# Expert weights of a two-block transformer: three of twelve 2 MB units loaded as two halves

## Chip, cores and metric

The kernel runs on one core of a Trainium2 chip. The metric is the device time in microseconds (us); three runs of the kernel before gave 2185.52, 2185.83 and 2186.62 us, median 2185.83. PE is the matrix engine, DVE, ACT and POOL are the vector, scalar and GpSimd engines, SP is the engine that issues nearly all DMA transfers, which run on 16 DMA engines.

## What is computed

Two transformer blocks over 256 tokens of width 1024, in 32-bit floats. Each ends in a mixture of experts: 16 experts with 2 per token in the first block, 32 with 4 per token in the second. All weights are read once from HBM, and the experts' are by far the most: 16 x 12 MB and 32 x 12 MB of some 720 MB.

```python
def grouped_moe(x, w_router, b_router, w_gate, w_up, w_down):
    ...
    for e in range(N_EXPERTS):
        h = jax.nn.silu(t @ w_gate[e]) * (t @ w_up[e])
        y = y + gate_dense[:, e:e + 1].astype(t.dtype) * (h @ w_down[e])
```

The second block's experts have one fused gate and up matrix (1024 x 2048) with biases and clamps, and a down matrix (1024 x 1024).

## The kernel before, in words

The program runs in phases: attention of the first block (phase a), the first expert loop (`m1`), the mixers of the second block (phase b), the second expert loop (`m2`), and a final norm. In an expert loop the tokens are cut into blocks of 64 rows of one expert; a table made on the chip says which expert each block uses. In the traced run there are 16 blocks in `m1` and 32 in `m2`.

The weights of a block are six units of 2 MB, 128 partitions of 16 KB each. In `m1` units 0 and 1 are the gate matrix, 2 and 3 the up matrix, 4 and 5 the down matrix, each unit half of the rows (`moe_units`). In `m2` units 0 to 3 are quarters of the fused matrix, 4 and 5 halves of the down matrix. A source row group `(p k)` puts 4 (down, and all of `m1`) or 2 (fused) neighbouring rows in one partition, so the 16 KB of a partition are contiguous in HBM.

`ring` has six slots (`SLOTS`), one for each unit (`PLACE`). SP loads block 0 as earlier phases free the slots (line 1295). In the loop (lines 1302 to 1306) it reads the table, and for each unit waits until PE has used that slot in the block before (semaphore `m1_used` or `m2_used`, one count per unit), and issues the next transfer; it counts up `m1_full0` to `m2_full5` when all of it has landed. PE's loop (`blocks`, line 919) does for block i: scatter of the block before (L833), gather of the tokens (L796), turning of the hidden values (L842), in `m2` the biases (L808), units 4 and 5 of block i (`product`, L816), turning of the put matrix (L847), then units 0 to 3 of block i+1 (L816 in `m1`, `both_products` L826 in `m2`). It waits for each unit's `full` count just before its products. SP's transfers all go down one queue in the order 0 to 5.

In `m1` the loop is cut in two after 7 blocks (`SPLIT`): between the halves PE does products for phase b (`context_rk`, L777). ACT and DVE wait on the `used` counts too, to read the finished sums from PSUM (L1589, L1598, L2234, L2237, L2248).

Outside the loops PE's work sets the pace; in phase a the `ada_w` units (`ada_units`, issued at L1284) are 2 MB each too, but cut as 128 partitions x 2 rows of 2048 floats from a wider matrix.

Of the kernel before, what the change touches and what calls it, by code (L numbers as in the profile page):

```python
# [21 lines left out]
SLOTS = 6  # L22
# [3 lines left out]
FF = 1024  # L26
# [81 lines left out]
def two_block_kernel(nc, a, consts, bias_rows, mod_rows, out):  # L108

    with ExitStack() as ctx:  # L110
# [150 lines left out]
        units_a, UA = [], {}  # L261
# [63 lines left out]
        def moe_slot(m, j):  # L325
            return part(m, j, 2, 2048) if m == "m2" and j < 4 else part(m, j, 4, 1024)

# [69 lines left out]
        def _(pe):  # L397
# [383 lines left out]
            def moe(m, src):  # L781
# [6 lines left out]
                full = [S(f"{m}_full{j}") for j in range(SLOTS)]  # L788
# [22 lines left out]
                def product(dst, chunks, j):  # L811

                    for k in range(4):
                        kk = 4 * (j % 2) + k
                        for f in range(2):
                            i = mm(dst[half[f], :], chunks[kk], weights[j][:, k, f * 512:(f + 1) * 512],  # L816
                                   start=(kk == 0), stop=(kk == KC - 1))
                    i.then_inc(S(f"{m}_used"), 1)

                def both_products(chunks, j):  # L820

                    for w, dst in ((0, G), (1, U)):
                        for k in range(2):
                            for f in range(2):
                                at = w * FF + f * 512
                                i = mm(dst[half[f], :], chunks[2 * j + k], weights[j][:, k, at:at + 512],  # L826
                                       start=False, stop=(j == 3 and k == 1))
                    i.then_inc(S(f"{m}_used"), 1)
# [25 lines left out]
                def up(j):  # L854
                    if biased:
                        both_products(token_chunks, j)
                    else:
                        product((G, U)[j // 2], token_chunks, j)
# [10 lines left out]
                pe.nop().then_inc(S(f"{m}_used"), SLOTS)  # L869
# [29 lines left out]
                pe.wait_ge(full[0], 16)  # L899
                up(0)  # L900
# [10 lines left out]
                for j in (1, 2, 3):  # L911
                    pe.wait_ge(full[j], 16)
                    up(j)
# [3 lines left out]
                def blocks(lo, hi):  # L917

                    with pe.Fori(lo, hi) as i:
# [13 lines left out]
                        for j in (4, 5):  # L933
                            pe.wait_ge(full[j], 16 * i + 16)
                            product(DN, hid_chunks, j)
# [3 lines left out]
                        for j in range(4):  # L939
                            pe.wait_ge(full[j], 16 * i + 32)  # L940
                            up(j)
# [19 lines left out]
                for j in (4, 5):  # L961
                    pe.wait_ge(full[j], 16 * n)
                    product(DN, hid_chunks, j)
# [308 lines left out]
        def _(sp):  # L1272
# [17 lines left out]
            def experts(m):  # L1290

                E, NB = MOE[m]
                for j, src in enumerate(moe_units(m, 0)):
                    sp.wait_ge(*unit_done[BEFORE[m][j]])
                    sp.dma_start(moe_slot(m, j), src).then_inc(S(f"{m}_full{j}"), 16)
# [6 lines left out]
                with sp.Fori(1, n) as i:  # L1302
                    e = sp.value_load(table[0:1, bass.ds(i, 1)], min_val=0, max_val=E - 1)
                    for j, src in enumerate(moe_units(m, e)):
                        sp.wait_ge(S(f"{m}_used"), SLOTS * i + j + 1)
                        sp.dma_start(moe_slot(m, j), src).then_inc(S(f"{m}_full{j}"), 16)
                return [(S(f"{m}_used"), SLOTS * n + j + 1) for j in range(SLOTS)]
# [117 lines left out]
        def _(act):  # L1425
# [148 lines left out]
            def moe(m):  # L1574
# [12 lines left out]
                def activated(i):  # L1587
                    if m == "m1":
                        act.wait_ge(S(f"{m}_used"), SLOTS * i + 8)  # L1589
# [7 lines left out]
                def down_out(i):  # L1597
                    act.wait_ge(S(f"{m}_used"), SLOTS * i + 12)  # L1598
# [199 lines left out]
        def _(dve):  # L1798
# [346 lines left out]
            def moe(m):  # L2145
# [85 lines left out]
                def hidden(i):  # L2231
                    if m == "m1":
                        dve.wait_ge(S(f"{m}_act"), i + 1)
                        dve.wait_ge(S(f"{m}_used"), SLOTS * i + 10)  # L2234
                        tt(hid_lined, natural(act_g), natural(U[:, :]), ALU.mult).then_inc(S(f"{m}_hid"), 1)  # L2235
                    else:
                        dve.wait_ge(S("m2_used"), SLOTS * i + 10)  # L2237
# [9 lines left out]
                def down_out(i):  # L2247
                    dve.wait_ge(S(f"{m}_used"), SLOTS * i + 12)  # L2248
# [305 lines left out]
```

## Time and profile before

| | |
|---|---|
| runs | 2185.52, 2185.83, 2186.62 us; median 2185.83 |
| profiled execution | one more execution; the page gives its span, 2183.7 us from the first to the last instruction |
| PE busy | 2099.9 us, 96% of the span |
| DMA | 720.54 MB, mean 330 GB/s |
| granted PE clock | mean 0.998 |
| `m1` | first unit used at 228.55 us, last products of the blocks end at 692.66 us |
| `m2` | first unit used at 1245.02 us, last products of the blocks end at 2172.4 us |

Busy PE is not the same as a PE that sets the time: a product's record lasts until its modelled end, and short idle times sum up. The DMA share is the mean over 16 engines; 1.01 is full. A transfer's "us to landing" runs from its issue by SP until the last of its 16 parts is in, and so has the queue ahead of it in it.

### The profile page before, as it was taken

The numbers are of one execution on the slowest core, as the hardware profiler recorded it, in microseconds if no ns is written. First come the engines' busy times: TensorE is split into PE (matmuls) and PEld (weight loads), VectorE is DVE, ScalarE is ACT, GpSimd is POOL, SyncE is SP. The second block draws the span as 40 slices with busy tenths as digits, with TensorE's granted clock in tenths as the row PEclk, the third lists the DMA queues.
The fourth block names the chain that finished last, engine by engine and source line by source line (L and its number), as shares of the span: only waits on it lengthen the run. The fifth ranks groups of instructions, "written<-read, shape, count | busy, mean of one in ns | idle before, by whom it ended". The sixth has DMA issues, their size and how long they took to land.

```text
span 2183.7 us, 23084 instructions
## 1 busy us (share of the span) xinstructions
PE 2099.9 (96%) x9051; PEld 906.0 (41%) x9054; DVE 482.6 (22%) x1086; ACT 318.0 (15%) x487; POOL 42.0 (2%) x67
## 2 busy tenths in 40 slices
PE   8999999999999999999999999999999999999997
PEld 6745333343324465555465433333333333333332
DVE  0235211101113411001042422222221222222212
ACT  1521111000001142211032111111110011111000
POOL 2000000000000000000000000000000000000000
PEclk9999999999999999999999999999999999999999
DMA  9773999999999323225244299999999999999997
GB/s 371 282 274 141 394 429 428 429 410 429 428 428 401 116 77 109 87 89 193 87 188 151 106 429 428 429 428 428 429 429 428 429 428 428 429 428 429 429 429 296
DMA packets 83290, 720.54 MB, mean 330 GB/s; under 512 B 6411, under 2 KB 11776, under 8 KB 42640
## 3 DMA queue, kind: packets, MB, share of 16 engines
q1 hardware_dynamic: 80864, 713.76, 78.9%
q0 software_dynamic: 2384, 6.21, 0.9%
q8 instruction: 28, 0.46, 0.1%
q14 instruction: 14, 0.11, 0.0%
HBM read 718.87 MB, written 1.08 MB: 330 GB/s over the span
## 4 chain that ended last, share of the span: by engine, by line
PE 58%; DMA 37%; DVE 3%; ACT 1%; issue 1%; POOL 0%; SPq 0%; ACTq 0%; DVEq 0%
DMA ring<-in_exp_w_gu 27%; PE bank L816 11%; DMA ring<-in_w_up 10%; PE bank L436 10%; PE bank L826 10%; PE bank L466 3%; PE bank L528 3%; PE bank L1062 3%; PE bank L453 3%; PE bank L1073 3%; PE bank L833 1%; PE bank L796 1%; PE bank L547 1%; PE bank L808 1%; PE bank L1198 1%
## 5 line engine op out<-in xcount | busy, mean ns | idle before, releaser
L816 PE MATMUL bank<-ring,pool 128*64 128x512 f32 x2560 | 567.4, 595 | 18.3 <-DMA ring<-in_w_up 15.7
L826 PE MATMUL bank<-ring,pool 128*64 128x512 f32 x2048 | 451.8, 595 | 23.9 <-DMA ring<-in_exp_w_gu 23.9
L816 PEld LDWEIGHTS bank<-ring,pool 128*64 128x64 f32 x2560 | 176.5, 137 | 363.2 <-issue 329.1
L826 PEld LDWEIGHTS bank<-ring,pool 128*64 128x64 f32 x2048 | 141.6, 137 | 311.1 <-issue 253.6
L436 PE MATMUL bank<-ring,pool 128*128 128x512 f32 (+2 forms) x512 | 213.3, 576 | 1.3 <-issue 1.3
L436 PEld LDWEIGHTS bank<-ring,pool 128*128 128x128 f32 x512 | 96.9, 190 | 112.8 <-issue 105.8
L1595 ACT ACTIVATE pool<-pool 128x512 f32<-128x512 f32 x32 | 20.1, 630 | 741.4 <-DVE pool L2238 741.4
L2238 DVE TENSOR_SCALAR pool<-bank 128x512 f32<-128x512 f32 x32 | 22.1, 691 | 418.1 <-PE bank L826 418.1
L1438 ACT ACTIVATE pool<-bank 128x512 f32<-128x512 f32 (+1 forms) x104 | 60.4, 580 | 324.4 <-PE bank L1125 63.9
L833 PE MATMUL bank<-pool,junk 64*128 64x512 f32 x400 | 99.4, 615 | 2.6 <-ACT pool L1438 1.1
L796 PE MATMUL bank<-pool 128*64 128x512 f32 x384 | 93.0, 605 | 0.1
L466 PE MATMUL bank<-ring,pool 128*128 128x512 f32 x192 | 84.3, 594 | 1.4 <-ACTq L1440 1.4
L1585 ACT ACTIVATE pool<-bank 128x512 f32<-128x512 f32 x46 | 48.9, 1064 | 224.0 <-PE bank L796 224.0
L2235 DVE TENSOR_TENSOR pool<-pool,bank 128x512 f32<-128x512 f32 x16 | 16.7, 1044 | 229.5 <-PE bank L816 198.9
L2250 DVE TENSOR_TENSOR pool<-bank,pool 128x512 f32<-128x512 f32 x32 | 22.1, 691 | 203.4 <-PE bank L816 203.4
L833 PEld LDWEIGHTS bank<-pool,junk 64*128 64x128 f32 x400 | 34.5, 186 | 66.3 <-issue 63.1
L808 PE MATMUL bank<-pool,junk 32*64 32x512 f32 x256 | 61.8, 600 | 0.0
L528 PE MATMUL bank<-pool,ring 128*128 128x256 f32 x256 | 58.0, 388 | 1.1 <-DVEq L1856 1.1
L1073 PE MATMUL bank<-ring,pool 128*128 128x512 f32 x128 | 55.7, 593 | 0.8 <-issue 0.8
L453 PE MATMUL bank<-ring,pool 128*128 128x512 f32 x128 | 55.2, 593 | 0.8 <-ACTq L1440 0.8
L1062 PE MATMUL bank<-pool,ring 128*128 128x256 f32 x256 | 55.9, 379 | 0.0
L1339 POOL TENSOR_TENSOR root<-root,power 128x1 f32<-128x1 f32 (+2 forms) x20 | 17.9, 896 | 1914.3 <-DVE root L2517 944.3
(389 smaller groups left out, 1493.1 us busy)
## 6 DMA issues: line engine op xcount, KB each, us to landing
ring<-in_exp_w_gu SPq DMA_DIRECT2D x128, 2048.0 KB, 23.8
ring<-in_exp_w_down SPq DMA_DIRECT2D x64, 2048.0 KB, 20.0
ring<-in_w_gate SPq DMA_DIRECT2D x32, 2048.0 KB, 21.6
ring<-in_w_up SPq DMA_DIRECT2D x32, 2048.0 KB, 24.6
ring<-in_w_down SPq DMA_DIRECT2D x32, 2048.0 KB, 20.6
ring<-in_w_in SPq DMA_DIRECT2D x21, 2048.0 KB, 7.9
ring<-in_ada_w SPq DMA_DIRECT2D x12, 2048.0 KB, 19.1
ring<-in_w_out SPq DMA_DIRECT2D x4, 2048.0 KB, 7.6
```

The source lines that it names most:

```text
L436: i = mm(ps[:, 0:width], src[:, k, t * P:(t + 1) * P], w[:, k, 0:width], start=(k == 0), stop=(k == w.shape[1] - 1))
L453: i = mm(ps[t, f][:, :], srcT[:, kk, t * P:(t + 1) * P], w[:, k, f * 512:(f + 1) * 512], start=(kk == 0), stop=(kk == 4 * units - 1))
L466: i = mm(banks[tiles[name, t, f][0]][:, :], srcT[:, kk, t * P:(t + 1) * P], w[:, k, f * 512:(f + 1) * 512], start=(kk == 0), stop=(kk == K ...
L528: i = mm(ps[:, m * T:(m + 1) * T], w[:, k, (2 * mp_ + m) * P:(2 * mp_ + m + 1) * P], xT[:, k, :], start=(k == 0), stop=(k == KC - 1))
L796: i = mm(XG[half[f], :], pick[:, t, :], src[:, t, f * 512:(f + 1) * 512], start=(t == 0), stop=(t == TC - 1))
L808: i = mm(dst[half[f], :], this_expert, bgu_rows[:, at:at + 512], start=True, stop=False)
L816: i = mm(dst[half[f], :], chunks[kk], weights[j][:, k, f * 512:(f + 1) * 512], start=(kk == 0), stop=(kk == KC - 1))
L826: i = mm(dst[half[f], :], chunks[2 * j + k], weights[j][:, k, at:at + 512], start=False, stop=(j == 3 and k == 1))
L833: i = mm(Y[t, f][:, :], put[half[f], t * P:(t + 1) * P], y_slot[half[f], :], start=False, stop=last, skip_group_check=True)
L1062: i = mm(ps[:, c * T:(c + 1) * T], in_rows[:, j, k * P:(k + 1) * P], dec2[:, j, :], start=(j == 0), stop=(j == 3))
L1073: i = mm(ps[:, :], uT[h % 2][:, k, t * P:(t + 1) * P], w[:, k, :], start=(k == 0), stop=(k == KC - 1))
L1438: freed(af(dst, view(ps), func, scale=scale), name)
```

## The change

Each loop gets a table `PARTS` of how many transfers a unit is loaded in: two for unit 4 in `m1`, two for units 3 and 4 in `m2`. `share` cuts slot and source along the rows of a partition, so that each of the two transfers brings 128 partitions x 8 KB. The second transfer counts up a semaphore of its own (`m1_rest4`, `m2_rest3`, `m2_rest4`). PE waits for each half just before that half's products and counts `used` once per half; `both_products` does the gate and up products of one half before those of the other. SP waits for each half's own `used` count before it reloads that half. In `m1` the first or only transfers of the units use the semaphores of phase a again. All thresholds on `used` are restated for 7 and 8 counts per block. Hunks that only restate them are left out here.

```diff
--- before.py
+++ after.py
@@ -325,6 +325,30 @@
         def moe_slot(m, j):
             return part(m, j, 2, 2048) if m == "m2" and j < 4 else part(m, j, 4, 1024)
 
+        PARTS = {"m1": (1, 1, 1, 1, 2, 1), "m2": (1, 1, 1, 2, 2, 1)}
+
+        def arrived(m, j, c):
+
+            if c:
+                return S(f"{m}_rest{j}")
+            if m == "m1":
+                return S(f"a_full{PLACE[m][j]}")
+            return S(f"{m}_full{j}")
+
+        def arrivals(m, j, c, n):
+
+            before = len(range(PLACE[m][j], len(units_a), SLOTS)) if m == "m1" and c == 0 else 0
+            return 16 * before + 16 * n
+
+        def released(m, j, c=0):
+
+            return sum(PARTS[m][:j]) + c + 1
+
+        def share(m, j, c, w):
+
+            n = w.shape[1] // PARTS[m][j]
+            return w[:, c * n:(c + 1) * n, :]
+
         MOE = {"m1": (E1, NB1), "m2": (E2, NB2)}
         PLACE = {"a": (0, 1, 2, 3, 4, 5), "m1": (4, 5, 0, 1, 2, 3), "b": (4, 5, 0, 1), "m2": (3, 2, 5, 0, 1, 4)}
         BEFORE = {"a": {}, "m1": {j: ("a", len(units_a) - 6 + j) for j in range(SLOTS)},
@@ -808,24 +831,31 @@
                             i = mm(dst[half[f], :], this_expert, bgu_rows[:, at:at + 512], start=True, stop=False)
                     i.then_inc(S(f"{m}_biased"), 1)
 
-                def product(dst, chunks, j):
-
+                def product(dst, chunks, j, n):
+
+                    per = 4 // PARTS[m][j]
                     for k in range(4):
+                        if k % per == 0:
+                            pe.wait_ge(arrived(m, j, k // per), arrivals(m, j, k // per, n))
                         kk = 4 * (j % 2) + k
                         for f in range(2):
                             i = mm(dst[half[f], :], chunks[kk], weights[j][:, k, f * 512:(f + 1) * 512],
                                    start=(kk == 0), stop=(kk == KC - 1))
-                    i.then_inc(S(f"{m}_used"), 1)
-
-                def both_products(chunks, j):
-
-                    for w, dst in ((0, G), (1, U)):
-                        for k in range(2):
-                            for f in range(2):
-                                at = w * FF + f * 512
-                                i = mm(dst[half[f], :], chunks[2 * j + k], weights[j][:, k, at:at + 512],
-                                       start=False, stop=(j == 3 and k == 1))
-                    i.then_inc(S(f"{m}_used"), 1)
+                        if k % per == per - 1:
+                            i.then_inc(S(f"{m}_used"), 1)
+
+                def both_products(chunks, j, n):
+
+                    per = 2 // PARTS[m][j]
+                    for c in range(PARTS[m][j]):
+                        pe.wait_ge(arrived(m, j, c), arrivals(m, j, c, n))
+                        for w, dst in ((0, G), (1, U)):
+                            for k in range(per * c, per * (c + 1)):
+                                for f in range(2):
+                                    at = w * FF + f * 512
+                                    i = mm(dst[half[f], :], chunks[2 * j + k], weights[j][:, k, at:at + 512],
+                                           start=False, stop=(j == 3 and k == 1))
+                        i.then_inc(S(f"{m}_used"), 1)
 
                 def scatter(last=False):
                     for t in range(TC):
@@ -931,14 +959,12 @@
                         turn_gathered()
                         pe.wait_ge(S(f"{m}_hidT"), i + 1)
                         for j in (4, 5):
-                            pe.wait_ge(full[j], 16 * i + 16)
-                            product(DN, hid_chunks, j)
+                            product(DN, hid_chunks, j, i + 1)
                         pe.wait_ge(S(f"{m}_pick_g"), i + 1)
                         pe.wait_ge(S(f"{m}_xgT"), i + 2)
                         turn_put()
                         for j in range(4):
-                            pe.wait_ge(full[j], 16 * i + 32)
-                            up(j)
+                            up(j, i + 2)
 
                 if m == "m1":
                     blocks(0, SPLIT)
@@ -1292,7 +1317,8 @@
                 E, NB = MOE[m]
                 for j, src in enumerate(moe_units(m, 0)):
                     sp.wait_ge(*unit_done[BEFORE[m][j]])
-                    sp.dma_start(moe_slot(m, j), src).then_inc(S(f"{m}_full{j}"), 16)
+                    for c in range(PARTS[m][j]):
+                        sp.dma_start(share(m, j, c, moe_slot(m, j)), share(m, j, c, src)).then_inc(arrived(m, j, c), 16)
                 if m == "m1":
                     sp.wait_ge(S("nT_ready"), 4)
                     sp.wait_ge(S("m1_rows_made"), TC)
@@ -1302,9 +1328,10 @@
                 with sp.Fori(1, n) as i:
                     e = sp.value_load(table[0:1, bass.ds(i, 1)], min_val=0, max_val=E - 1)
                     for j, src in enumerate(moe_units(m, e)):
-                        sp.wait_ge(S(f"{m}_used"), SLOTS * i + j + 1)
-                        sp.dma_start(moe_slot(m, j), src).then_inc(S(f"{m}_full{j}"), 16)
-                return [(S(f"{m}_used"), SLOTS * n + j + 1) for j in range(SLOTS)]
+                        for c in range(PARTS[m][j]):
+                            sp.wait_ge(S(f"{m}_used"), sum(PARTS[m]) * i + released(m, j, c))
+                            sp.dma_start(share(m, j, c, moe_slot(m, j)), share(m, j, c, src)).then_inc(arrived(m, j, c), 16)
+                return [(S(f"{m}_used"), sum(PARTS[m]) * n + released(m, j, PARTS[m][j] - 1)) for j in range(SLOTS)]
 
 
             sp.dma_start(cst[:, 0:P], consts[:, 0:P]).then_inc(S("ld_ident"), 16)
@@ -1595,7 +1622,7 @@
                         af(act_g, gate_1, ACT.Sigmoid, scale=SWIGLU).then_inc(S(f"{m}_act"), 1)
 
                 def down_out(i):
-                    act.wait_ge(S(f"{m}_used"), SLOTS * i + 12)
+                    act.wait_ge(S(f"{m}_used"), sum(PARTS[m]) * (i + 2))
                     act.wait_ge(S(f"{m}_scattered"), i + 1)
                     act.activation(y_slot, DN[:, :], ACT.Copy).then_inc(S(f"{m}_y_slot"), 1)
 
@@ -2231,10 +2258,10 @@
                 def hidden(i):
                     if m == "m1":
                         dve.wait_ge(S(f"{m}_act"), i + 1)
-                        dve.wait_ge(S(f"{m}_used"), SLOTS * i + 10)
+                        dve.wait_ge(S(f"{m}_used"), sum(PARTS[m]) * (i + 1) + released(m, 3, PARTS[m][3] - 1))
                         tt(hid_lined, natural(act_g), natural(U[:, :]), ALU.mult).then_inc(S(f"{m}_hid"), 1)
                     else:
-                        dve.wait_ge(S("m2_used"), SLOTS * i + 10)
+                        dve.wait_ge(S("m2_used"), sum(PARTS[m]) * (i + 1) + released(m, 3, PARTS[m][3] - 1))
                         ts(gate_1, G[:, :], LIMIT, None, ALU.min).then_inc(S("m2_gate"), 1)
                         ts(up_1, U[:, :], LIMIT, -LIMIT, ALU.min, ALU.max).then_inc(S("m2_halves"), 1)
                         dve.wait_ge(S("m2_act"), i + 1)
```

PE, the second loop, end of the loop body: units 2 and 3 of the next block, before the change (`m2_full3`: first or only transfer of unit 3 landed; `m2_rest3`: its second). `x7` and `x3` are products that follow without a wait.

```order
L826 MATMUL bank<-ring,pool 64x512 [waits m2_full2]
L826 MATMUL bank<-ring,pool 64x512 x7
L826 MATMUL bank<-ring,pool 64x512 [waits m2_full3]
L826 MATMUL bank<-ring,pool 64x512 x7
L919 ISA
L919 COMPARE_AND_BRANCH
```

The same place of PE's program after the change:

```order
L856 MATMUL bank<-ring,pool 64x512 [waits m2_full2]
L856 MATMUL bank<-ring,pool 64x512 x7
L856 MATMUL bank<-ring,pool 64x512 [waits m2_full3]
L856 MATMUL bank<-ring,pool 64x512 x3
L856 MATMUL bank<-ring,pool 64x512 [waits m2_rest3]
L856 MATMUL bank<-ring,pool 64x512 x3
L947 ISA
L947 COMPARE_AND_BRANCH
```

The eight products of unit 3 stand as four and four, with a wait between them.

PE, the first loop, units 4 and 5, before (`a_full2`, `a_full3`: the semaphores of phase a that stand after the change for unit 4's first transfer and unit 5).

```order
L934 ISA [waits m1_hidT]
L816 MATMUL bank<-ring,pool 64x512 [waits m1_full4]
L816 MATMUL bank<-ring,pool 64x512 x7
L816 MATMUL bank<-ring,pool 64x512 [waits m1_full5]
L816 MATMUL bank<-ring,pool 64x512 x7
```

The same two units after the change:

```order
L839 ISA [waits m1_hidT]
L842 MATMUL bank<-ring,pool 64x512 [waits a_full2]
L842 MATMUL bank<-ring,pool 64x512 x3
L842 MATMUL bank<-ring,pool 64x512 [waits m1_rest4]
L842 MATMUL bank<-ring,pool 64x512 x3
L842 MATMUL bank<-ring,pool 64x512 [waits a_full3]
L842 MATMUL bank<-ring,pool 64x512 x7
```

Again the eight products of unit 4 are cut in two, and unit 5 is as before.

SP, the first loop, reload of units 3 to 5, before (`m1_used` is PE's count).

```order
L1306 DMA ring<-in_w_up 128x4096 [waits m1_used]
L1305 REGISTER_ALU
L1306 DMA ring<-in_w_down 128x4096 [waits m1_used]
L1305 REGISTER_ALU
L1306 DMA ring<-in_w_down 128x4096 [waits m1_used]
L1302 REGISTER_ALU
```

The same reloads after the change:

```order
L1333 DMA ring<-in_w_up 128x4096 [waits m1_used]
L1332 REGISTER_ALU
L1333 DMA ring<-in_w_down 128x2048 [waits m1_used]
L1332 REGISTER_ALU
L1333 ISA [waits m1_used]
L1333 DMA ring<-in_w_down 128x2048
L1332 REGISTER_ALU
L1333 DMA ring<-in_w_down 128x4096 [waits m1_used]
L1328 REGISTER_ALU
```

Unit 4 is two transfers of half the size, each with a wait of its own, and nothing has changed places.

## Rows read from the trace of the kernel before

**Rows 1.** The page, gigabytes per second in 40 slices of the span.

```profile
GB/s 371 282 274 141 394 429 428 429 410 429 428 428 401 116 77 109 87 89 193 87 188 151 106 429 428 429 428 428 429 429 428 429 428 428 429 428 429 429 429 296
```

**Rows 2.** The chain that ended last, second loop: start us, us, what.

```profile
1514.67 25.49 DMA ring<-in_exp_w_gu
...
2131.36 25.48 DMA ring<-in_exp_w_gu
```

**Rows 3.** Table of stretches; after each engine: PEclk, DMA share, GB/s.

```profile
300.00:440.00 140.00, 128.05 (x588) 41.99 (x586) 17.86 (x39) 15.77 (x18) 0.00 (x0) 1.00 1.01 428
1500.00:2150.00 650.00, 627.15 (x2882) 205.94 (x2880) 141.31 (x290) 64.32 (x65) 0.00 (x0) 1.00 1.01 428
```

**Rows 4.** The chain, first blocks of the second loop.

```profile
1303.02 13.88 PE bank L826 x64
...
1331.11 13.88 PE bank L826 x64
```

**Rows 5.** Table of stretches, start of the second loop.

```profile
1252.30:1253.30 1.00, 1.00 (x8) 0.33 (x6) 0.85 (x5) 0.58 (x1) 0.00 (x0) 1.00 0.00 0
1256.00:1276.00 20.00, 20.00 (x95) 6.66 (x92) 5.81 (x11) 2.98 (x3) 0.00 (x0) 1.00 1.01 431
```

**Rows 6.** Line 1284, first and fourth of four transfers: issue, and time to landing.

```profile
L1284 SPq DMA_DIRECT2D ring<-in_ada_w x1: 367/367/367, 56.6 to 56.6; - x1
DMA to landing us min/median/max: 14.4/14.4/14.4
...
L1284 SPq DMA_DIRECT2D ring<-in_ada_w x1: 368/368/368, 61.8 to 61.8; - x1
DMA to landing us min/median/max: 24.1/24.1/24.1
```

**Rows 7.** Table of stretches, while those transfers land.

```profile
76.00:81.00 5.00, 5.00 (x25) 4.40 (x24) 0.96 (x1) 3.83 (x4) 0.00 (x0) 1.00 1.02 421
```

**Rows 8.** Line 1306 over the whole span: transfers issued, and time to landing.

```profile
L1306 SPq DMA_DIRECT2D ring<-in_exp_w_down x62: 332/333/333, 1271.3 to 2145.2; - x62
...
L1306 SPq DMA_DIRECT2D ring<-in_w_down x30: 332/333/333, 253.5 to 665.2; - x30
...
DMA to landing us min/median/max: 7.6/21.9/25.7
```

**Rows 9.** The chain around line 777 in the first loop.

```profile
445.17 14.03 PE bank L777 x64
...
465.92 7.02 PE bank L816 x32
...
594.68 24.85 DMA ring<-in_w_up
```

**Rows 10.** SP's transfers in order of time: start us, us.

```profile
469.55 3.77 SPq L1306 DMA_DIRECT2D ring<-in_w_down  x2
```

**Rows 11.** Table of stretches around that issue.

```profile
468.00:469.00 1.00, 1.00 (x8) 0.38 (x6) 0.00 (x0) 0.00 (x0) 0.00 (x0) 1.00 0.57 229
470.00:470.50 0.50, 0.50 (x4) 0.14 (x2) 0.00 (x0) 0.00 (x0) 0.00 (x0) 1.00 0.00 0
```

**Rows 12.** Line 1306, unit 3 before and unit 0 behind: issue, landing.

```profile
L1306 SPq DMA_DIRECT2D ring<-in_w_up x1: 332/332/332, 445.2 to 445.2; - x1
DMA to landing us min/median/max: 25.6/25.6/25.6
...
L1306 SPq DMA_DIRECT2D ring<-in_w_gate x1: 342/342/342, 477.1 to 477.1; - x1
DMA to landing us min/median/max: 10.3/10.3/10.3
```

**Rows 13.** PE in order of time, last block, with its idle time.

```profile
2145.32 10.52 PE L826 MATMUL bank<-ring,pool 128*64 128x512 f32 x48
...
2156.89 3.65 PE L826 MATMUL bank<-ring,pool 128*64 128x512 f32 x16 [1.05 <-DMA ring<-in_exp_w_gu]
...
2165.31 7.09 PE L816 MATMUL bank<-ring,pool 128*64 128x512 f32 x32 [0.86 <-DVE pool L2245]
```

More of the change, by code:

```diff
@@ L787, in moe @@
                 Y = {(t, f): banks[4 + 2 * t + f] for t in range(TC) for f in range(2)}
-                full = [S(f"{m}_full{j}") for j in range(SLOTS)]
                 weights = [moe_slot(m, j) for j in range(SLOTS)]
@@ L852, in moe, with up @@
                 biased = m == "m2"
-                def up(j):
+                def up(j, n):
                     if biased:
-                        both_products(token_chunks, j)
+                        both_products(token_chunks, j, n)
                     else:
-                        product((G, U)[j // 2], token_chunks, j)
+                        product((G, U)[j // 2], token_chunks, j, n)
                 ps = open_tile(pe, (m, "pos"), bank=3)
@@ L867, in moe @@
                 filled(mm(ps[:, E:2 * E], before, sel[:, E:2 * E], start=False, stop=True), (m, "pos"))
-                pe.nop().then_inc(S(f"{m}_used"), SLOTS)
+                pe.nop().then_inc(S(f"{m}_used"), sum(PARTS[m]))
                 pe.nop().then_inc(S(f"{m}_put_ps"), 1)
@@ L898, in moe @@
                 pe.wait_ge(S(f"{m}_xgT"), 1)
-                pe.wait_ge(full[0], 16)
-                up(0)
+                up(0, 1)
                 pe.wait_ge(*stage(f"{m}_laid"))
@@ L911, in moe @@
                 for j in (1, 2, 3):
-                    pe.wait_ge(full[j], 16)
-                    up(j)
+                    up(j, 1)
                 pe.wait_ge(S("bank_free3"), uses[3])
@@ L939, in blocks @@
                         for j in range(4):
-                            pe.wait_ge(full[j], 16 * i + 32)
-                            up(j)
+                            up(j, i + 2)
                 if m == "m1":
@@ L961, in moe @@
                 for j in (4, 5):
-                    pe.wait_ge(full[j], 16 * n)
-                    product(DN, hid_chunks, j)
+                    product(DN, hid_chunks, j, n)
                 pe.wait_ge(S(f"{m}_y_slot"), n + 1)
@@ L1588, in activated @@
                     if m == "m1":
-                        act.wait_ge(S(f"{m}_used"), SLOTS * i + 8)
+                        act.wait_ge(S(f"{m}_used"), sum(PARTS[m]) * (i + 1) + released(m, 1))
                         act.wait_ge(S(f"{m}_hid"), i + 1)
@@ L2247, in down_out @@
                 def down_out(i):
-                    dve.wait_ge(S(f"{m}_used"), SLOTS * i + 12)
+                    dve.wait_ge(S(f"{m}_used"), sum(PARTS[m]) * (i + 2))
                     dve.wait_ge(S(f"{m}_scattered"), i + 1)
```

## Prediction

> **What bounds the kernel now.** I read four views in this order: the page's slices, the chain that ended last, the table of stretches, and the landings of single transfers (issue plus time to landing). A "unit" below is one 2 MB transfer of expert weights, six to a block (0 to 3 gate and up, 4 and 5 down).
>
> The slices show 428 to 429 GB/s in most of both loops [rows 1]. In the second loop the chain repeats: the transfer of unit 3, then PE using it; 21 blocks lie between 1514.67 and 2131.36 us, 29.37 each [rows 2]. That chain looks like a slot given back too late: PE frees unit 3, SP reissues it, 25.5 us pass. It isn't. Over 1500 to 2150 us the 16 DMA engines have a share of 1.01 and move 428 GB/s, and the same in the first loop [rows 3]. Five other units are queued ahead of unit 3, and 29.37 / 6 = 4.895 us is the landing distance of one unit. In the loop's first blocks PE needs 28.09 us per block [rows 4] with full slots, so DMA loses nothing there either; it is continuous from 1256 us on [rows 5]. So both loops last as long as their bytes need at this rate, plus the holes in the DMA stream, plus what PE has left to do after the last landing it waits for. An earlier give-back is worth something only at a hole, and an earlier arrival only at an end.
>
> **The change part by part.**
>
> *Twice the packets in the split units.* A unit is contiguous for 16 KB in each partition. A half is 8 KB, so a split unit has 256 packets instead of 128, and two transfers. The price is in the trace: the ada_w units have rows of 2048 floats, so they are 2 MB in 8 KB packets. Four were issued together; the first landed at 56.6 + 14.4 = 71.0 us, the fourth at 61.8 + 24.1 = 85.9 us [rows 6], three units in 14.9 us, 4.97 each. Against 4.895 that is +0.075 us per split unit. Rounding of the landings (0.1 us) makes it 0.04 to 0.11; the rate of 421 GB/s inside that stretch [rows 7] gives 2097 / 421 = 4.98, or +0.085. I take 0.075. Less than zero is excluded: the bytes are the same and no engine was idle.
> How many count: in the second loop 62 down units, so 31 reloaded blocks [rows 8]; up to the last unit 2 that PE waits for (below), units 3 and 4 of 30 blocks are ahead of it: 60 x 0.075 = +4.5 us (2.4 to 6.6). In the first loop 30 down units are 15 reloaded blocks; unit 4 of blocks 0 to 14 lands before the last unit 3: 15 x 0.075 = +1.1 us (0.6 to 1.7). All of it lies on the path.
>
> The Trainium skill (DMA: Bandwidth & Descriptors, "Why small descriptors are slow") names a fixed cost of about 3 cycles a packet; with the 850 MHz that the page gives the fabric, 8 more packets per engine would be an estimated 0.03 us per split unit. By that price the sum would come out near -0.8 us; the trace's 0.075 is more than twice it, and the trace decides.
>
> *The hole between the two halves of the first loop.* PE inserts 14.03 us of other products at 445.17 [rows 9], all slots fill, and DMA runs dry before PE has used unit 4. SP reissues it at 469.55 [rows 10]; the engines move nothing from 470.0 to 470.5 [rows 11]. Unit 3 before it landed at 445.2 + 25.6 = 470.8, unit 0 behind it at 477.1 + 10.3 = 487.4 [rows 12]: 16.6 us for three units that need 14.7, so 1.9 us lost. Now the first half of unit 4 is given back after half of its products: PE begins it at 465.92 [rows 9], 3.51 us per unit, so SP issues at about 467.8 and data flows 1.0 us later (at the second loop's start the 1.0 us after the issue is empty [rows 5]), 468.8. The rate first falls between 468 and 470, so the stream doesn't break; the second half's issue at 469.55 has 2.5 us of cover, and unit 5 (issue about 473.0, data 474.0) meets engines that finish near 473.9 at the earliest, 475.8 at the latest. Gain 1.9 us; ends 0 (the fastest engines still run dry and drag the rest) and 1.9. The loop after it is PE-bound for five blocks, but from 594.68 its last three wait for DMA again [rows 9], so the gain survives to its end. I take -1.9.
>
> *Holes elsewhere.* At the first block of the second loop the stream is full before unit 4 comes up [rows 5]: nothing to gain. Unit 3's half-wise give-back falls where at least three units are queued: nothing.
>
> *The end.* The last block is in sequence: PE works 10.52 us on units 0 to 2 (3.51 each in flow), idles 1.05 us for unit 3, then uses it in 3.65 [rows 13]. With halves the first lands 2.5 us before the second; PE runs straight on after unit 2 and reaches the second half 1.8 us later, 0.7 us after it landed. Gain 1.05 + 3.65 - 3.51 = 1.2 us; what then binds is unit 2, so not the full half unit (1.8). The floor is 0. The chain from there (hidden values, units 4 and 5 at 2165.31 [rows 13]) moves forward whole: unit 5 lands two units after unit 3, at 2156.9 + 9.8 = 2166.7, and PE wants it at 2165.3 - 1.2 + 3.5 = 2167.6 (both on the old clock), so 0.9 us of cover. -1.2 us. In the 30 blocks before, the same earlier finish is given back as a longer wait on unit 2: nothing. In the first loop unit 3 isn't split, so its end doesn't change.
>
> *Waits and instructions.* PE gets one more wait in each split unit; queued behind it are the rest of the same unit and the units after it. Units follow each other at 3.51 us with satisfied waits, and where PE binds (five blocks and eight) DMA sets the end anyway: 0. If this cost 0.1 us a block it would still be hidden, except at the end: +0.1. SP issues one or two more transfers of 0.33 us per block and waits for PE most of its time: 0. The semaphores reused from phase a change no order.
>
> Sum: +4.5 + 1.1 - 1.9 - 1.2 = **+2.5 us**. On the profiled span of 2183.7 that is 2186.2; the median of the runs, 2185.83, lies 2.1 above that span, so I predict **2188.3 us**.
>
> **The rivals.** About 0.2% (4.4 us) is what a measurement of this kernel can tell from no change.
> - *Cheap packets.* 0.04 us per split unit, the lower end: +3.0 - 3.1 = -0.1, 2185.7 us. For it: landings rounded to 0.1 us. Against: the rate of 421 beside 428 agrees with 0.075. 17%.
> - *The hole stays.* If PE's first half comes too late for the fastest engines, the 1.9 us aren't regained: 2190.2 us, just at the bound. For it: my margin there is about 0.1 us. Against: the slowest engine has 1.9 us more. 10%.
> - *Slower: each further transfer costs a pause.* Place: the 60 + 15 = 75 extra transfers in the stream. Price: between 0 and the 2.7 us by which the lone transfer after the hole (7.6 us from issue to landing at the least [rows 8]) exceeds 4.9. It decides from (4.4 + 3.1) / 75 = 0.10 us each, packets included. At 0.15 the time is 2185.8 + 11.3 - 3.1 = 2194 us. For it: no row shows 1 MB transfers in a stream. Against: the 2 MB ones show no pause. 13%.
> - *Faster: the finer give-back also lifts the stream.* For it: the chain passes through the give-back. Against: a share of 1.01 at 428 GB/s leaves no room; even with free packets the gains are 3.1, 2182.7. To pass 4.4 it needs a hole that I missed. 5%.
>
> The Trainium skill (DMA: Bandwidth & Descriptors, "Anatomy of one DMA") fits a transfer as 2.0 us plus its bytes at 436 GB/s. With 75 extra transfers at 2.0 us it would be some 150 us if each stood alone. In this stream the 2 MB units land 4.895 us apart where the fit has 6.8, so the fixed part is covered, and I give that extreme no chance of its own.
>
> **How the numbers follow.** My forecast has 55%, nearly all of it within 0.2%, as are the cheap packets and half of the staying hole; its upper tail, the other half and the pause are slower. Faster 5%, same 75%, slower 20%. The range reaches from below the cheap packets (with a further 1 us for scatter of the runs and a fuller gain at the end) to the point where the pause decides and a little beyond: 2184.2 to 2191.8.
>
> **What would show each step.** In the stretch 1500 to 2150 us: 428 GB/s falls to about 426 (12.58 MB in 29.52 us), the chain's period grows from 29.37 to 29.52. PE waits on unit 2 for 1.3 us and no longer on unit 3. The stretch 468 to 472 has full rate. From the last landing of unit 2 to the end 1.2 us less. I am wrong if the period grows by more than 0.25 us, if it doesn't grow, or if the hole stays.

## Result and profile after

| | before | after |
|---|---|---|
| median of 13 runs | 2185.90 us | 2190.18 us |
| ratio, 95% interval | | 1.0021 [1.0013, 1.0028] |
| span of the profiled execution | 2183.7 us | 2188.2 us |
| DMA packets | 83290 | 94810 |

The change makes the kernel 4.3 us slower (the interval: 2.8 to 6.1). The forecast was +2.5. The two profiled executions differ by 4.5 us, so they can be compared part by part. Of the 11520 further packets 10240 are those of the 80 split units; the other 1280 are under 512 B each, 16 for every further transfer.

The page of the profile after: GB/s in 40 slices, and the issues of the halves (number, KB each, median us to landing):

```profile
GB/s 371 281 290 122 406 427 427 428 411 428 426 427 389 116 77 112 88 85 192 94 181 160 106 426 425 427 427 428 426 426 426 424 427 428 426 426 426 426 426 308
...
ring<-in_exp_w_gu SPq DMA_DIRECT2D x64, 1024.0 KB, 26.4
ring<-in_exp_w_down SPq DMA_DIRECT2D x64, 1024.0 KB, 21.0
...
ring<-in_w_down SPq DMA_DIRECT2D x32, 1024.0 KB, 20.0
```

The slices that showed 428 to 429 in the second loop [rows 1] mostly show 426. The chain that ended last, in the second loop, and the table of stretches:

```profile
1512.51 25.64 DMA ring<-in_exp_w_gu
...
2132.33 25.65 DMA ring<-in_exp_w_gu
```

```profile
1500.00:2150.00 650.00, 624.11 (x2868) 203.99 (x2866) 140.97 (x287) 64.32 (x65) 0.00 (x0) 1.00 1.01 426
```

The two transfers of the chain are unit 2 now, no longer unit 3 [rows 2]. 21 blocks lie between them: (2132.33 - 1512.51) / 21 = 29.515 us, 0.149 more than before, for two split units. The share is still 1.01 [rows 3]: the engines are as busy, and move less.

PE in order of time, last block:

```profile
2149.72 7.09 PE L856 MATMUL bank<-ring,pool 128*64 128x512 f32 x32
2158.02 7.09 PE L856 MATMUL bank<-ring,pool 128*64 128x512 f32 x32 [1.21 <-DMA ring<-in_exp_w_gu]
...
2169.88 7.09 PE L842 MATMUL bank<-ring,pool 128*64 128x512 f32 x32 [0.86 <-DVE pool L2272]
```

PE waits 1.21 us for unit 2, then uses 2 and 3 in one piece. In [rows 13] it waited for unit 3. Before, unit 2 last landed at 2151.95, one unit ahead of unit 3 [rows 2], and unit 4's first product began 13.36 us later [rows 13]; now from 2132.33 + 25.65 = 2157.98 to 2169.88 it is 11.90.

Now the place where the first loop is cut. SP's transfers (x3: both halves of unit 4, and unit 5):

```profile
467.72 5.48 SPq L1333 DMA_DIRECT2D ring<-in_w_down  x3
```

Issue and time to landing of unit 3, unit 5 and the next unit 0:

```profile
L1333 SPq DMA_DIRECT2D ring<-in_w_up x1: 332/332/332, 445.1 to 445.1; - x1
...
DMA to landing us min/median/max: 25.9/25.9/25.9
```

```profile
L1333 SPq DMA_DIRECT2D ring<-in_w_down x1: 333/333/333, 472.9 to 472.9; - x1
...
DMA to landing us min/median/max: 10.5/10.5/10.5
```

```profile
L1333 SPq DMA_DIRECT2D ring<-in_w_gate x1: 342/342/342, 477.0 to 477.0; - x1
...
DMA to landing us min/median/max: 11.3/11.3/11.3
```

SP issues unit 4's first half 1.8 us earlier than the whole unit before [rows 10], as forecast. Yet unit 3 lands at 471.0 and unit 0 at 488.3: 17.3 us for three units, against 16.6 in [rows 12] and 14.8 by the landing distances of whole and split units (3 x 4.895 + 0.075). Nothing was regained. The table of stretches there shows why no single wait can be named:

```profile
468.00:470.00 2.00, 2.00 (x12) 0.66 (x10) 0.00 (x0) 0.00 (x0) 0.00 (x0) 1.00 0.84 266
470.00:472.00 2.00, 2.00 (x12) 0.72 (x10) 0.00 (x0) 0.00 (x0) 0.00 (x0) 1.00 1.00 389
472.00:474.00 2.00, 2.00 (x10) 0.54 (x8) 0.69 (x3) 0.60 (x1) 0.00 (x0) 1.00 0.86 348
474.00:476.00 2.00, 2.00 (x12) 0.72 (x10) 0.66 (x3) 0.00 (x0) 0.00 (x0) 1.00 1.09 401
476.00:478.00 2.00, 2.00 (x12) 0.67 (x10) 0.00 (x0) 0.00 (x0) 0.00 (x0) 1.00 0.94 344
```

The empty stretch of [rows 11] is gone, but the engines are below full rate for ten microseconds, and that at shares of 0.84 to 1.09. A full share at 389 or 401 GB/s says that packets take longer, not that none are there. The same 20 us, before and after:

```profile
466.00:486.00 20.00, 20.00 (x94) 6.63 (x94) 2.00 (x6) 1.19 (x2) 0.00 (x0) 1.00 0.94 379
```

```profile
466.00:486.00 20.00, 20.00 (x94) 6.58 (x92) 1.89 (x6) 1.19 (x2) 0.00 (x0) 1.00 0.97 382
```

In the full stream a share of 1.01 goes with 428 GB/s, 424 for a share of 1. By that, before, 0.94 would move 398: idle engines cost 30 GB/s and longer packets 19. After, 0.97 would move 411: idle engines cost 17, longer packets 29. The earlier issue did take away idle time, and most of it came back as longer packets. The packets' own times in the two traces agree: a packet of 16 KB takes 0.61 us in the full stream; after the change those from 474 to 480 us take 0.65 to 0.87 us on the mean of each microsecond, single ones up to 1.9.

The rate alone would still make the hole a little smaller after the change than before. But a unit has landed when the last of its 16 parts has, and the traces have the time of each part (a count of the unit's semaphore). Before the change the last part of unit 2 comes 1.3 us behind the mean of the 16 ahead of the hole, and that of unit 0 only 0.7 us behind it: the parts leave the hole nearer to each other. After the change it is 1.5 us ahead and 2.1 us behind the hole, and it stays 2.1 through the loop. Unit 5 is where that comes in: its parts land over 3.2 us, those of unit 4's second half over 1.6.

The account, after minus before. First loop: the last unit 3 lands 1.34 us later (678.27, 679.61), though the loop's stream began 0.65 us earlier (unit 5 of block 0 landed at 240.04, 239.39; phase a is not changed, and over the 14 profiles of this text that landing lies between 238.0 and 241.8, so this is scatter). The stream is 2.0 us longer. Of that 0.83 are the hole's: from unit 2's landing before it to unit 0's behind it 1.84 us were lost before (21.42 us, where four units need 19.58), and 2.67 after (22.33, where they need 19.66). Between the loops nothing changes (+1.38 at the second loop's first product, 1245.02 and 1246.40). Second loop up to the last landing of unit 2: (2157.98 - 1246.40) - (2151.95 - 1245.02) = +4.65. End: 11.90 - 13.36 = -1.46. Sum +4.6, by the spans +4.5.

### The profile page after: what moved, and what is told of

It reads as the page before. It is cut to its first block, busy times and chain, and to the rows that moved or that the text cites. A ratio compares the mean times of both kernels' runs of the same rounds, so it can differ in the third digit from the quotient of the medians.

```text
span 2188.2 us, 23413 instructions
## 1 busy us (share of the span) xinstructions
PE 2100.0 (96%) x9054; PEld 904.6 (41%) x9054; DVE 482.7 (22%) x1086; ACT 318.0 (15%) x487; POOL 42.0 (2%) x67
## 2 busy tenths in 40 slices
DMA packets 94810, 720.55 MB, mean 329 GB/s; under 512 B 7691, under 2 KB 13056, under 8 KB 43920
## 4 chain that ended last, share of the span: by engine, by line
PE 57%; DMA 39%; DVE 2%; ACT 1%; issue 1%; POOL 0%; SPq 0%; ACTq 0%; DVEq 0%
DMA ring<-in_exp_w_gu 27%; DMA ring<-in_w_up 12%; PE bank L842 10%; PE bank L460 10%; PE bank L856 10%; PE bank L490 4%; PE bank L552 3%; PE bank L1087 3%; PE bank L477 3%; PE bank L1098 3%; PE bank L863 1%; PE bank L819 1%; PE bank L571 1%; PE bank L831 1%; PE bank L1223 1%
## 5 line engine op out<-in xcount | busy, mean ns | idle before, releaser
L460 PEld LDWEIGHTS bank<-ring,pool 128*128 128x128 f32 x512 | 96.9, 190 | 112.8 <-issue 105.8
L490 PEld LDWEIGHTS bank<-ring,pool 128*128 128x128 f32 x192 | 36.3, 193 | 44.8 <-issue 43.9
```

The lines of the kernel that those rows point to most:

```text
L460: i = mm(ps[:, 0:width], src[:, k, t * P:(t + 1) * P], w[:, k, 0:width], start=(k == 0), stop=(k == w.shape[1] - 1))
L490: i = mm(banks[tiles[name, t, f][0]][:, :], srcT[:, kk, t * P:(t + 1) * P], w[:, k, f * 512:(f + 1) * 512], start=(kk == 0), stop=(kk == K ...
```

## Experiments

Two questions stood open after the result. Is the price of a split unit that of its smaller packets, or a pause at each further transfer? And is the hole in the first loop **late** (refills come too late, an earlier one cures it) or **fixed** (a restart costs about 2 us whatever is done)? Where a kernel ran only once, its profile is read and not its time: 15 runs of the kernel before, taken beside `best`, lie between 2183.6 and 2191.4 us.

### Packets alone, transfers alone

`packets6`: the kernel before, but in the second loop the rows of each unit are grouped so that a partition's data are two pieces of 8 KB. Still one transfer a unit, in all six units.

```diff
-  w[bass.ds(e, 1), n * i:n * i + n, :].rearrange("o (p k) f -> p (o k) f", p=P)
+  w[bass.ds(e, 1), n * i:n * i + n, :].rearrange("o (h p k) f -> p (o h) (k f)", p=P, h=2)
```

> The kernel before, with every unit of the second loop read by one transfer in 8 KB packets (other rows of the expert's matrix come to a partition, so the values of the second block are not the reference's; sizes, waits and give-backs are as before). Theory: the 0.075 us per split unit is a price of the packets. Then 183 units up to the last unit 2 cost 13.7 us, the loop's period grows by 0.45 to 29.82 us, and the time by about 13.5. Rival: it is a price of the second transfer; then nothing changes.

Measured: 2199.27 us, ratio 1.0067 [1.0051, 1.0084], so +13.6 us where +13.5 were expected. Chain and stretch:

```profile
1516.66 25.95 DMA ring<-in_exp_w_gu
...
2143.03 25.95 DMA ring<-in_exp_w_gu
```

```profile
1500.00:2150.00 650.00, 620.98 (x2834) 200.69 (x2832) 140.02 (x286) 64.36 (x65) 0.00 (x0) 1.00 1.01 422
```

(2143.03 - 1516.66) / 21 = 29.827 us a block, 0.461 more than before, 0.077 for each of six units. The change has 0.149 / 2 = 0.075. The packets alone explain it, and nothing is left for the further transfer.

`transfers6`: the kernel before, each unit of the second loop as two transfers of 64 partitions x 16 KB, so packets as large as before. The edit, in short:

```diff
-  sp.dma_start(moe_slot(m, j), src).then_inc(S(f"{m}_full{j}"), 16)
+  for c in range(2):                  # the loads of m2
+      rows = slice(64 * c, 64 * c + 64)
+      sp.dma_start(moe_slot(m, j)[rows], src[rows]).then_inc(S(f"{m}_full{j}"), 16)
```

> The kernel before, with every unit of the second loop brought by two transfers of 64 partitions each, still in 16 KB packets; PE waits for both, and gives the slot back whole. Theory of the packets: the period stays 29.37 us and the time within 1 us. Rival, a price per transfer: period 29.82, +13.5 us. A pause of 0.15 us per transfer: period 30.3, +27 us.

Measured: 3117.84 us, ratio 1.4266 [1.4242, 1.4289]:

```profile
1500.00:2150.00 650.00, 428.81 (x1416) 124.95 (x1418) 68.61 (x138) 32.82 (x33) 0.00 (x0) 0.79 1.01 212
```

Half the rate at the same share. In the trace a packet of 16 KB takes 1.24 us on the mean, where it took 0.61. Both theories missed: the run changed something that neither speaks of, how many partitions a transfer covers, and so doesn't separate them. `packets6` does that by itself.

### One unit at a time in the second loop

`m2u3` and `m2u4`: the change with only unit 3, or only unit 4, of the second loop split.

```diff
-  PARTS = {"m1": (1, 1, 1, 1, 2, 1), "m2": (1, 1, 1, 2, 2, 1)}
+  PARTS = {"m1": (1, 1, 1, 1, 1, 1), "m2": (1, 1, 1, 2, 1, 1)}   # m2u3
+  PARTS = {"m1": (1, 1, 1, 1, 1, 1), "m2": (1, 1, 1, 1, 2, 1)}   # m2u4
```

> Only unit 3 of the second loop is split. By the packets' price and the end's gain: period 29.44 us (29.37 + 0.075), last unit 2 lands 30 x 0.075 = 2.25 us later against the first product of the loop, and from that landing to the end 30.2 us instead of 31.7: +0.8 us in the second loop. If the end's gain belongs to unit 4's halves, 31.7 stays and it is +2.3.

> Only unit 4 of the second loop is split. Period 29.44 us, last unit 2 2.25 us later; from that landing to the end 31.7 us as before, since PE wants unit 4 only 8 us after it is there: +2.3 us in the second loop. If the halves of unit 4 give the end's gain: +0.8.

Single runs, spans 2187.5 and 2188.3 us. The end of the chain of `m2u3`, then of `m2u4`:

```profile
2130.02 25.57 DMA ring<-in_exp_w_gu
2155.63 7.11 PE bank L856 x32
2167.49 8.80 PE bank L842 x32
```

```profile
2134.24 25.58 DMA ring<-in_exp_w_gu
2159.86 3.68 PE bank L856 x16
2168.29 8.73 PE bank L842 x32
```

The period of a block is 29.45 us in both, 0.08 more than before: one price per split unit, whichever it is. In `m2u3` 2167.49 - (2130.02 + 25.57) = 11.90 us lie between unit 2's landing and unit 4's first product, exactly as after the change. In `m2u4` the chain still goes through unit 3, landing at 2159.82, and 2168.29 - 2159.82 = 8.47 us follow; before, unit 3 landed at 2156.84 and unit 4's product began at 2165.31 [rows 13], also 8.47. So the gain at the end is unit 3's alone, and unit 4's split in the second loop buys nothing for its 30 x 0.075 = 2.3 us. From the loop's first product to the end the two need 941.3 and 942.6 us against 938.7; without the 1.7 us of the next paragraph that is +0.9 and +2.2, as expected.

Both last rows show 8.7 to 8.8 us where the products of units 4 and 5 (x32: 16 of the program, each in two parts) took 7.1. The table of stretches of `m2u3` has the reason, a granted clock of 0.57 there, that is, part of the stretch at the lower level, 1.2 GHz:

```profile
2166.00:2168.00 2.00, 1.14 (x8) 0.62 (x10) 1.02 (x2) 0.00 (x0) 0.00 (x0) 1.00 0.96 410
2168.00:2172.00 4.00, 4.00 (x14) 1.27 (x12) 0.00 (x0) 0.00 (x0) 0.00 (x0) 0.57 0.04 16
```

PE was busy for 1.14 us of the 2 just before. The fall is in 5 of 14 profiles (`m2u3`, `m2u4`, `rk28`, `rk24`, `m1u45`), the kernel before slightly altered among them, so it isn't the change's doing. The first four of them were taken on one and the same chip; whether the chip has a part in it, no run shows. It moves a span by 1.7 us, so spans of single profiles are not compared below that.

### The hole in the first loop

`m1only`: only unit 4 of the first loop split. `rk2`: the kernel before, but the 14 us of inserted products in two pieces of 7, after 5 and after 10 blocks.

```diff
+  PARTS = {"m1": (1, 1, 1, 1, 2, 1), "m2": (1, 1, 1, 1, 1, 1)}   # m1only, in the change
-  SPLIT = 7
+  SPLIT = (5, 10)                                                # rk2, in the kernel before
```

> Only the first loop's unit 4 is split. As I forecast it, 15 x 0.075 less the hole's 1.9: the last unit 3 of the first loop lands 0.8 us earlier, time -0.8. By the profile after, the hole isn't regained: +1.1 to +1.8 us at that landing and in the time, and the stream runs below 428 GB/s from 468 to 482 us. The second loop's stretch from its first product to the end stays at 938.7 us.

> The kernel before, with the 14 us of products for phase b put into the first loop in two pieces of 7 us, after 5 and after 10 blocks, not in one after 7. If the hole is what one long piece makes of the queue, neither piece makes one (12.6 us of queue at unit 4's reissue, less 7): no stretch of the first loop below 425 GB/s, last unit 3 lands 1.9 us earlier, time -1.9. If the hole comes from leaving and entering the loop, there are two of them: +1.9.

Measured: `m1only` 2188.29 us, 1.0014 [1.0005, 1.0024], 2.6 us more than before (1.1 to 5.2); `rk2` 2185.23 us, 1.000 [0.999, 1.001]. Stretch 462 to 492 us, first `m1only`, then `rk2`:

```profile
462.00:492.00 30.00, 28.86 (x135) 9.88 (x136) 4.42 (x9) 3.30 (x4) 0.00 (x0) 1.00 0.99 404
```

```profile
462.00:492.00 30.00, 29.43 (x140) 10.00 (x138) 4.80 (x13) 2.25 (x3) 0.00 (x0) 1.00 1.01 428
```

In `m1only` the hole is still there: from unit 2's landing (465.8) to unit 0's (487.6) 21.82 us, 2.16 more than the 19.66 its bytes need. Its last unit 3 lands 1.2 us later, counted from the landing of unit 5 of block 0 (439.4 us against 438.2), as the second half of the expectation had it. In `rk2` units land every 4.9 us throughout, and the last unit 3 lands 1.8 us earlier, counted in the same way (436.4 us). Its median is 0.4 us under before's, within an interval of 2 us either way: the hole's worth is seen in the profile, not in the times.

Now the question how much must be queued when a unit is issued. `rk28` and `rk24`: the kernel before with 28 and 24 of the 32 inserted products (the piece is 12.30 and 10.57 us; the sums of phase b lack the rest). `m1half28`: unit 4 of the first loop split and 28 products. `m1u45`: units 4 and 5 of the first loop both split, all 32 products.

```diff
-  for k in range(KC):                                # line 776
+  for k in range(4 if mp_ == 1 and c == 1 else KC):  # rk28, m1half28
+  for k in range(4 if mp_ == 1 else KC):             # rk24
+  PARTS = {"m1": (1, 1, 1, 1, 2, 2), "m2": (1, 1, 1, 1, 1, 1)}   # m1u45
```

> The kernel before with 28 of the 32 products that PE inserts into the first loop (a quarter of one sum is left out, so some keys of the second block's context are incomplete): 12.28 us instead of 14.03, so the whole of unit 4 comes back 1.75 us sooner, as much as its first half does in the changed kernel. If only lateness makes the hole, 1.86 lost us become 0.1 to 0.3. If a nearly dry queue is slow by itself, as in the run with only the first loop split, 1 us or more stays lost.

> The same with 24 of 32 products (both sums of the second half take four of eight parts): 10.5 us, unit 4 back 3.5 us sooner. Both theories: no loss with a queue of 2 us or more; if 1 us is still lost, the near-dry queue reaches further than one packet per engine.

> Only the first loop's unit 4 split, and 28 of the 32 products inserted, as in the run with 12.28 us (a quarter of one sum is left out). All give-backs come 1.75 us sooner. By lateness 0 us lost; if the halves themselves are slow at that place, more than the 0.4 us that the whole unit lost there.

> The first loop with units 4 and 5 both split, the second loop whole. If the hole stays in the halved kernel because unit 5 comes back too late behind the two halves, unit 5's first half, issued 1.8 us sooner, cures it: 0 to 0.7 us lost between 466 and 488 us. If transfers of half the size feed nearly dry engines worse, 2 us or more stay lost.

Stretch 462 to 492 us of `rk28`, `rk24`, `m1half28`, `m1u45`, in this order:

```profile
462.00:492.00 30.00, 28.87 (x138) 10.21 (x139) 5.17 (x10) 3.26 (x4) 0.00 (x0) 1.00 1.01 422
```

```profile
462.00:492.00 30.00, 29.44 (x140) 9.98 (x138) 3.79 (x8) 2.24 (x3) 0.00 (x0) 1.00 1.01 427
```

```profile
462.00:492.00 30.00, 28.89 (x136) 9.81 (x134) 4.29 (x9) 3.29 (x4) 0.00 (x0) 1.00 1.01 426
```

```profile
462.00:492.00 30.00, 28.87 (x136) 9.86 (x136) 4.43 (x9) 3.31 (x4) 0.00 (x0) 1.00 1.00 413
```

The stretch doesn't begin with the same transfer in each, so the landings measure better. "Cover" is the time from an issue to the landing of what is queued before it; "lost" is what unit 2's to unit 0's landing took beyond the bytes' need:

| | issue of unit 4 (first half), cover | issue of unit 5, cover | us lost | the same by the mean of the 16 parts |
|---|---|---|---|---|
| before | 469.55, 1.3 | 473.0, 4.2 | 1.8 | 2.4 |
| after | 467.72, 3.3 | 472.9, 3.4 | 2.7 | 2.0 |
| `m1only` | 467.58, 3.3 | 472.7, 3.4 | 2.2 | 1.5 |
| `m1u45` | 467.59, 3.6 | 471.0 (first half), 5.1 | 0.4 | 1.0 |
| `rk28` | 467.35, 3.4 | 470.8, 4.9 | 0.4 | 0.6 |
| `rk24` | 464.26, 4.8 | 467.7, 6.2 | 0 | 0.1 |
| `m1half28` | 467.72, 4.8 | 472.9, 4.6 | 0 | 0.1 |

For `m1u45` SP's rows show both units by halves:

```profile
467.59 5.65 SPq L1333 DMA_DIRECT2D ring<-in_w_down  x4
```

So "late" holds and "fixed" falls: `m1u45` has the same hole in PE's give-back as `m1only` and loses 0.4 us instead of 2.2 (by the mean of the parts 1.0 instead of 1.5). In the change it is unit 5, left whole, that comes back 3.4 us before the queue is through, and lands 7.1 us behind unit 4's second half instead of 4.9 (6.6 in `m1only`). That a whole unit behind halves isn't slow by itself shows in `m1half28`: SP's issues of units 4 and 5 there stand at the same 467.72 to 472.9 us as after the change, but 1.6 us more is queued, and nothing is lost. Its stretch:

```profile
466.00:486.00 20.00, 20.00 (x94) 6.55 (x92) 1.90 (x6) 1.20 (x2) 0.00 (x0) 1.00 1.01 424
```

A cover near 3.4 us isn't enough although an issue needs only 1.0 us until data flow [rows 5]; with 4.6 or more nothing is lost here. The expectations of `rk24`, `m1half28` and `m1u45` came true for "late"; `rk28` lost 0.4 us, between its two theories (0.1 to 0.3, or 1 and more). The last column says how much the loss is that of the stream and how much that of one slow part: the change gained 0.4 us by the mean (2.4 to 2.0), and came out 0.8 us worse by the landings because the slowest part fell further behind the rest. Why the packets take longer near a dry queue, and why those of some parts more than others, is not settled. Every row of the table is one profile.

### Keeping only what pays

`ends`: the kernel before with unit 3 in halves only in the last block of each loop (the last turn of SP's and PE's loops written out behind the loop; the second half counts up `ld_ident`, a semaphore from the start of the program). `best`: `ends` and `rk2` together.

```diff
+  reload(1, n - 1)
+  reload(None, None, last=True)
   ...
+  if last and j == 3:
+      sp.dma_start(dst[:, :h], src[:, :h]).then_inc(S(f"{m}_full{j}"), 16)
+      sp.dma_start(dst[:, h:], src[:, h:]).then_inc(S("ld_ident"), 16)
```

> The kernel before with unit 3 split in the last block of each loop alone. From the landing of the last unit 2 to the first product of unit 4 in the second loop 11.9 us instead of 13.4; in the first loop 1.3 us less; the hole as before (1.5 to 1.9 us). -2.7 us. Rival as above: 0.

> The kernel before with the 14 us of products in two pieces, and unit 3 split in the last block of each loop alone (a peeled copy of the loop's body; no half give-back). If the packets' price is paid only where a unit is split, it falls to 0.15 us in all; the hole's 1.9 us and 1.3 + 1.5 us at the two ends are gained: -4.5 us, period of the second loop 29.37. If the end's gain needs PE to run ahead over many blocks, only -1.9.

`ends` ran once. Its span is 2183.4 us, 0.2 under before's where 2.7 were expected; by parts: its first loop's stream began 1.1 us later (scatter, as above). The last unit 2 of the second loop lands 11.96 us before unit 4's first product, as expected (11.9). The first loop's end gained 0.9 us and not 1.3. And at 640 to 660 us two units landed 0.8 us late in all with 18 us and more queued ahead of them, so not at a dry queue. The cause is open; a loss of less than 1 us in one profile can be something else than the hole.

`best`: 2181.77 us in 11 runs against 2185.91, ratio 0.9982 [0.9973, 0.9991], so 4 us faster than before (expected 4.5), where the change is 4 us slower. Its stretch at the old hole, and the end of its chain:

```profile
462.00:492.00 30.00, 29.43 (x140) 10.01 (x138) 3.79 (x8) 2.25 (x3) 0.00 (x0) 1.00 1.01 428
```

```profile
1511.14 25.50 DMA ring<-in_exp_w_gu
...
2098.66 25.50 DMA ring<-in_exp_w_gu
...
2142.07 13.91 PE bank L832 x64
2160.73 7.11 PE bank L819 x32
```

The period is (2098.66 - 1511.14) / 20 = 29.376 us as before. From the landing of unit 5 of block 0 to the end of the first loop's products it is 449.78 us against 452.62: 1.8 from the hole and 1.0 from the end, where unit 5's landing binds next. In the second loop 1.3 at the end, where PE now runs its four units through (13.91 us, no wait). Together 4.1; the spans differ by 4.6. Against `rk2`, which has only the two pieces, the first loop is 1.0 us shorter.

## Why the prediction was right and wrong

The time lies inside the range, 1.9 us above the forecast. The prediction's last sentence calls it wrong "if the hole stays", and the hole stayed: the price of the packets and the gain at the end were nearly right, and the gain at the hole wasn't there.

| step | forecast | measured (profiles) |
|---|---|---|
| split units, second loop | +4.5 | +4.65 |
| split units, first loop | +1.1 | +1.2 (the rest of +2.0) |
| hole in the first loop | -1.9 | +0.8 |
| end of the second loop | -1.2 | -1.5 |
| loads of the first loop begin earlier (scatter) | 0 | -0.65 |
| sum | +2.5 | +4.5 |

**The packets' price was right**, and for the right reason. The row to take it from was not the expert weights' own but another matrix with 8 KB pieces [rows 6]; 0.075 there, 0.075 in the change, 0.077 in `packets6`. *Cheap packets* (0.04) fell, and with it the price of an estimated 0.03 from the Trainium skill (DMA: Bandwidth & Descriptors, "Why small descriptors are slow"): the runs have 2.5 times that. The prediction's other figure from the Trainium skill's same page, 2.0 us plus the bytes ("Anatomy of one DMA"), is stated there for transfers that GpSimd issues; these are SP's, so it says little of them, and it enters no sum. *A pause per further transfer* fell as well: `packets6` has none of the further transfers and costs as much.

**The failed step is "The hole between the two halves of the first loop".** It put the gain at 1.9 us and it came out as a loss of 0.8 (in `m1only`, 0.3). What it said of unit 4 held: SP issued at 467.72 (forecast 467.8), and none of the stretches of 2 us was empty. It took "data arrive before the last engine is through" as enough. For unit 5 it set the arrival (474.0) against engines finishing at 473.9 to 475.8, called that met, and added nothing for a cover so thin. The runs show unit 5 landing 2.2 us late (1.7 in `m1only`) when it is issued 3.4 us before the queue's end, and on time with 4.6. The step counted empty engines alone. What it put at nothing is packets that take longer near a dry queue (29 GB/s of the rate from 466 to 486 us, against 17 for idle engines) and the slowest of a unit's 16 parts, which came out of the hole 2.1 us behind their mean where before it was 0.7: by the mean the earlier issue gained 0.4 us, by the landings it lost 0.8. The rival *the hole stays*, 10%, is what came. It speaks of PE's first half, but its two numbers, 0.1 and 1.9 us, are those of unit 5's arrival against the engines at 473.9 and 475.8, and it is at unit 5 that `m1u45` puts the loss. That its 2190.2 us is the measured time is luck: the hole came out 0.8 us worse than it says, the end 0.3 better, and 0.65 is scatter.

**The end was right in place and short in size.** The term counted 1.05 us of idle time and 0.14 of products. In the last block before, PE also began unit 2 0.4 us after it had landed (2152.3 against 2151.95); with landings later by the packets' price, that slack is used up, and the interval from landing to end shrinks by 1.5. `m2u3` and `m2u4` show that it is unit 3's gain alone. Of the chances: the measured ratio, 1.0021, lies just on the prediction's own bound of 0.2% between "same" and "slower", though the interval, 1.0013 to 1.0028, leaves no doubt of a loss.

## What to carry to other kernels

Where the transfers of a loop are queued back to back and the engines' share is 1, splitting them gave nothing inside the loop here and cost the price of the smaller packets in every block; split only the transfer that PE waits for last, and only in the last block. At a hole, don't count from "the issue comes before the queue is dry": read the landings of two or three units behind it, and ask of each unit, not only of the first, how much queue is left when it is issued. Cutting the other work in two, so that the slots never all filled, removed the hole without any split.

## What the hardware showed

- 2 MB in packets of 8 KB instead of 16 KB: +0.075 to 0.077 us each (428 to 422 GB/s when all units are so), at the same share of 1.01.
- Two transfers of 64 partitions in place of one of 128 (`transfers6`): 212 instead of 428 GB/s with a share of 1.01, whole kernel 2186 to 3118 us. The share alone doesn't tell that the rate is halved.
- Near a dry queue (the change, 468 to 478 us) the share stays at 0.84 to 1.09 while the rate is 266 to 401 GB/s.
- A hole can bring the 16 parts of a transfer nearer together or further apart, and they keep that distance afterwards: the last part came 0.7 us behind the mean before the change and 2.1 after it (1.3 and 1.5 ahead of the hole).
- Near the end of the second loop the granted clock falls for some 3 us in 5 of 14 profiles, and the products of units 4 and 5 take 8.7 to 8.8 instead of 7.1 us.
